# Quarters of the prompt memory's projection moved into the sequence mixers, and one normalisation moved behind the linear attention

**Trace summary.** The page is one execution under the profiler, slowest core; times in us unless marked ns, Lnnn a source line. Parts: engine busy times, 40 slices in busy tenths (PEclk is TensorE's granted clock), DMA queues, the critical chain, the costliest instruction groups (busy, mean ns, idle before and its releaser), DMA issues.

```text
span 1411.5 us, 23318 instructions
## 1 busy us (share of the span) xinstructions
PE 1375.7 (97%) x8148; PEld 1131.1 (80%) x8148; DVE 894.0 (63%) x1850; ACT 594.0 (42%) x1607; POOL 206.0 (15%) x330
## 2 busy tenths in 40 slices
PE   8999899999998999999999999999999999999999
PEld 6676767777775899999976677677778669999999
DVE  1337658888325878797423565688882258878964
ACT  2166647767215333320012766577761253333200
POOL 1001112221011222220000101211200121222200
PEclk9999989999989999999999998999998999999999
DMA  7331434443034344444433323444421353444442
GB/s 272 111 121 60 168 104 130 124 112 96 21 128 170 120 150 134 136 136 144 141 133 123 106 93 121 129 129 114 123 69 60 105 185 120 150 127 143 132 137 88
DMA packets 79718, 175.24 MB, mean 124 GB/s; under 512 B 11793, under 2 KB 46130, under 8 KB 78706
## 3 DMA queue, kind: packets, MB, share of 16 engines
q1 hardware_dynamic: 75952, 164.11, 36.5%
q0 software_dynamic: 3360, 9.18, 2.1%
q10 hardware_dynamic: 290, 0.45, 0.1%
HBM read 167.42 MB, written 6.29 MB: 123 GB/s over the span
## 4 chain that ended last, share of the span: by engine, by line
PE 62%; DVE 25%; ACT 9%; issue 3%; DMA 1%; SPq 1%; DVEq 0%
PE pair L517 13%; PE pair L877 8%; DVE area L1675 8%; PE pair L878 8%; PE pair L1149 8%; PE pair L992 5%; ACT area L1871 4%; PE bank L1149 3%; PE bank L913 2%; DVE area L1693 2%; DVE area L1699 2%; PE pair L884 2%; ACT area L1877 2%; PE pair L969 2%; DVE area L1691 2%
## 5 line engine op out<-in xcount | busy, mean ns | idle before, releaser
L517 PE MATMUL pair<-xg,slot 128*128 128x320 f32 x768 | 212.2, 434 | 3.0 <-DMA slot<-in_weights 2.2
L1544 DVE TENSOR_REDUCE small<-sq 128x8 f32<-128x512 f32 x256 | 168.1, 682 | 47.2 <-ACT sq L2110 45.4
L517 PEld LDWEIGHTS pair<-xg,slot 128*128 128x128 f32 x768 | 144.9, 190 | 65.9 <-issue 2.9
L2110 ACT ACTIVATE sq<-pair 128x512 f32<-128x512 f32 x256 | 152.3, 595 | 5.8 <-DVE small L1544 5.8
L1675 DVE TENSOR_TENSOR area<-slot 128x512 f32<-128x512 f32 (+1 forms) x128 | 85.4, 668 | 42.7 <-PE pair L1149 42.7
L1118 PE MATMUL pair<-sq,area 128*128 128x160 f32 x736 | 112.1, 301 | 0.1
L877 PE MATMUL pair<-wkq,area 128*128 128x288 f32 x320 | 107.6, 418 | 0.0
L1118 PEld LDWEIGHTS pair<-sq,area 128*128 128x128 f32 x736 | 102.8, 190 | 1.9 <-DVE area L1675 1.2
L878 PE MATMUL pair<-wkq,area 128*128 128x288 f32 x320 | 103.8, 406 | 0.0
L1871 ACT ACTIVATE area<-area 128x336 f32<-128x336 f32 (+6 forms) x114 | 62.1, 549 | 94.1 <-DVE area L1693 79.9
L2315 POOL DMA_INDIRECT krT<-in_cache_r,kr_rows x64 | 61.2, 956 | 223.8 <-PE pair L884 221.4
(11 more groups left out here) (456 smaller groups left out, 2700.9 us busy)
## 6 DMA issues: line engine op xcount, KB each, us to landing
slot<-in_weights SPq DMA_DIRECT2D x216, 512.0 KB, 3.6
area<-in_cache SPq DMA_DIRECT2D x160, 130.0 KB, 2.1
kept<-in_cache SPq DMA_DIRECT2D x96, 130.0 KB, 2.2
slot<-in_weights SPq DMA_DIRECT2D x18, 384.0 KB, 3.6
xg<-in_ssd_t SPq DMA_DIRECT2D x2, 1024.0 KB, 4.7
area<-in_ssd_n SPq DMA_DIRECT2D x2, 1024.0 KB, 11.6
hs_out<-area POOLq DMA_DIRECT2D x2, 1024.0 KB
x<-in_x SPq DMA_DIRECT2D x4, 320.0 KB, 6.4
```

The lines of the kernel that those rows point to most:

```text
L517: last = mm(out[:, 0:T], w[:, k, :], xg[:, k, :], start=(k == 0), stop=(k == KD - 1))
L1544: dve.tensor_reduce(ssk[:, t % 2, 8 * j:8 * j + 8], ksq[k % 3], AX.X, ALU.add).then_inc(V.fire(on["k_summed"]), 1)
L2110: f(ksq[k % 3].rearrange("p (a h) d -> p a h d", a=2), b4[:, :, :, NQ - at:NQ - at + 64], ACT.Square).then_inc(A.fire(on["key_free"]), 1)
```

**Timings so far.**

| | before |
|---|---|
| time, median of 3 (lowest to highest) | 1406.98 us (1404.48 to 1411.47) |
| the profiled execution's own time / its span | 1413.27 us / 1411.5 us |
| busy in the span: PE, DVE, ACT, POOL | 1375.7, 894.0, 594.0, 206.0 us |
| mean granted TensorE clock over the span | 0.976 |
| layer 0, prompt's attention on PE | 122.27 to 150.56 us |
| granted clock 164.04 to 176.23 us, 176.23 to 193.56 us | 0.72, 0.65 |
| granted clock in layer 1: 849.25 to 865.98, 865.98 to 878.59, 878.59 to 892.70 us | 0.80, 0.73, 0.83 |
| state space's sum of squares on PE (L778), layer 0 | starts at 176.23 us, 1.34 us |
| linear attention's first matmul on PE (L810), layer 0 | 177.51 us |
| cache attention's first matmul on PE (L877), layer 0 | 193.56 us |

**Reference program.**

```python
for l in range(2):
    mk, mv = mem_kv(mem_prompt, lp)          # prompt memory: 256 tokens x 1024
    xp, ... = trunk_layer(xp, ..., mla_attend_prompt, mk, mv, ...)     # 256 prompt tokens
    xs, ... = trunk_layer(xs, ..., attend_s (paged cache), cache_mem_k[l], cache_mem_v[l], ...)  # 8 samples x 8

def mem_kv(mem, lp):
    k = rms_norm((mem @ lp['mem_wk']).reshape(b, n, MEM_HEADS, MEM_HEAD_DIM), lp['mem_k_norm'])
    v = (mem @ lp['mem_wv']).reshape(b, n, MEM_HEADS, MEM_HEAD_DIM)

def trunk_layer(x, ...):
    h = rms_norm(x, norm_mix) @ w_in
    o_mla = mla_attend(...)                  # 8 heads
    o_ssd, ... = ssd_mixer(...)              # state space, 4 heads; ends in
                                             #   y = rms_norm(y * silu(z)) over 2 groups of 128
    o_gla, ... = gla_mixer(...)              # linear attention, 4 heads; ends in
                                             #   o = rms_norm(o) over 4 heads of 64, times silu(g)
    x = x + concat([o_mla, o_ssd, o_gla]) @ w_o
    x = x + mem_attend(rms_norm(x, norm_mem), mem_k, mem_v, lp)
    x = x + conv_ffn(...)
```

**Modification.** On PE, a quarter of part 1 instead of a half follows the scores of heads 1 to 4, the first half of part 2 goes in quarters to steps 8 and 9 of the prompt's attention, its second half before the third and the fourth transposed tile of `tokens_first`, the first half of part 3 between the two `yi` products of the state space mixer (the samples' states), and the second half behind them. ACT's copies move along: part 1 to step 5, part 4 to step 8, part 2 behind the token tiles, part 3 behind the exponential of `gek`. The sum of squares of the state space's output moves on PE from before the linear attention to the inside of `gla`, behind its last output product; its logarithm and exponential on ACT move behind the square of the linear attention's output, which now has rows 2 and 3 of `sq`; `ssd_out` on DVE moves behind the last state.

```diff
--- before.py
+++ after.py
@@ -648,10 +648,12 @@
                 for h in range(HEADS + 3):
                     if h < HEADS:
                         prompt_scores(l, h)
-                    if 1 <= h <= 6:
-                        memory_keys(l, (h + 1) // 2, range(0, 4) if h % 2 else range(4, KD))
+                    if 1 <= h <= 4:
+                        memory_keys(l, 1, quarter(h - 1))
                     if h == 7:
                         memory_keys(l, 4)
+                    if h in (8, 9):
+                        memory_keys(l, 2, quarter(h - 8))
                     if 0 <= h - 2 < HEADS:
                         prompt_values(l, h - 2)
                     if h >= 3:
@@ -666,6 +668,9 @@
                 for i in range(3):
                     last = mm(b[:, i * 132:(i + 1) * 132], misc[:, i * P:(i + 1) * P], pc(l, "wsel"), **F)
                 last.then_inc(banks.full("gate", l), 1)
+
+            def quarter(i):
+                return range(2 * i, 2 * i + 2)
 
             def tokens_first(l):
 
@@ -677,6 +682,8 @@
                     pe.transpose(b[0:TS, 2 * P:3 * P], gv[:, f - 4, TP:T], cc("ident")).then_inc(banks.full("tok", l, f), 1)
                 pe.wait_ge(*on["xu_ready"].at(l))
                 for f in range(4):
+                    if f >= 2:
+                        memory_keys(l, 2, quarter(f))
                     b = banks.open("mix", "tok", l, f)
                     pe.wait_ge(*banks.before("tok", l, f))
                     for i in range(2):
@@ -740,6 +747,8 @@
                 pe.wait_ge(*banks.emptied("h1", l))
                 pe.wait_ge(hT_in, 16 * (l + 1))
                 for g in range(2):
+                    if g:
+                        memory_keys(l, 3, range(0, 4))
                     b = banks.open("mix", "yi", l, g)
                     pe.wait_ge(*banks.before("yi", l, g))
                     mm(b[:, P:TP], h1[:, g, :], xu[:, 4 + g, P:TP], **F)
@@ -747,6 +756,7 @@
                         at = TP + NQ * s
                         last = mm(b[:, at:at + NQ], hT[:, g, s, :], xu[:, 4 + g, at:at + NQ], **F)
                     last.then_inc(banks.full("yi", l, g), 1)
+                memory_keys(l, 3, range(4, KD))
                 for g in range(2):
                     b = banks.open("mix", "y", l, g)
                     pe.wait_ge(*banks.before("y", l, g))
@@ -838,6 +848,7 @@
                         last = mm(out, gsb[:, s, :], qtm[:, hh::2, TP + NQ * s:TP + NQ * s + NQ],
                                   start=False, stop=(s == NB - 1))
                 last.then_inc(banks.full("o", l, 4), 1)
+                ssd_norm(l)
                 pe.wait_ge(*on["vm_ready"].at(l))
                 for half in range(2):
                     rows = slice(32 * half, 32 * half + 32)
@@ -855,7 +866,7 @@
                 for g in range(2):
                     b = banks.open("mix", "o_ss", l, g)
                     pe.wait_ge(*banks.before("o_ss", l, g))
-                    mm(b[:, 0:T], cc("blk64"), sq[:, g, :], **F).then_inc(banks.full("o_ss", l, g), 1)
+                    mm(b[:, 0:T], cc("blk64"), sq[:, 2 + g, :], **F).then_inc(banks.full("o_ss", l, g), 1)
 
             def cache_group(l, t):
 
@@ -1212,7 +1223,6 @@
                 gla_decay(l)
                 ssd(l)
                 gla_inputs(l)
-                ssd_norm(l)
                 gla(l)
                 gla_norm(l)
                 cache(l)
@@ -1520,7 +1530,6 @@
                             ALU.add).then_inc(V.free("dS", l, c), 1)
                         states(l, (c - 1) // 2, (c - 1) % 2)
                     dve.wait_ge(*V.last)
-                ssd_out(l)
                 dve.wait_ge(gsb_in, 16 * (l + 1))
                 TTO(gso, gsb, ge[:, TP + NQ - 1:T:NQ].unsqueeze(2).broadcast_to([P, NB, 64]), ALU.mult).then_inc(V.step(), 1)
                 dve.wait_ge(*V.last)
@@ -1530,6 +1539,7 @@
                     o = gso[:, 4 * half:4 * half + 4, :]
                     TTO(o, o, b[:, 0:256].rearrange("p (b v) -> p b v", b=4), ALU.add).then_inc(V.free("dSs", l, half), 1)
                 states(l, 1, 1)
+                ssd_out(l)
                 dve.wait_ge(*on["o_rs"].at(l))
                 for g in range(2):
                     STT(mix[:, 6 + g, :], osb[:, g, :], pc(l, "g_gla", g), qtm[:, g, :], ALU.mult, ALU.mult).then_inc(V.step(), 1)
@@ -2003,8 +2013,10 @@
                         copy(olat[:, h - 3, 0:TP], b[:, 0:TP]).then_inc(A.free("ol", l, h - 3), 1)
                     if h == 2:
                         zg_sigmoid(l, 1)
-                    if h in (2, 4, 6, 7):
-                        memory_keys(l, (h + 1) // 2)
+                    if h == 5:
+                        memory_keys(l, 1)
+                    if h == 8:
+                        memory_keys(l, 4)
 
             def token_tile(l, k):
 
@@ -2027,6 +2039,7 @@
                 act.wait_ge(*on["zg_done"].at(l, 2))
                 for k in range(4):
                     token_tile(l, k)
+                memory_keys(l, 2)
                 gla_decay(l)
                 act.wait_ge(*on["cs_diff"].at(l))
                 exp(wnd, wnd).then_inc(A.fire(on["wend_exp"]), 1)
@@ -2043,6 +2056,7 @@
                         copy(h1, b[:, :].rearrange("p (w c) -> p w c", w=4)).then_inc(A.free("h1", l), 1)
                 act.wait_ge(*on["g_diff"].at(l))
                 exp(gek, gek, scale=1.0 / 16).then_inc(A.fire(on["gek_ready"]), 1)
+                memory_keys(l, 3)
                 own_samples(l, bm, 256, "bm_ready")
                 act.wait_ge(hnat_in, 16 * (l + 1))
                 for g in range(2):
@@ -2053,12 +2067,6 @@
                 gla_keys(l)
                 act.wait_ge(*on["y_ready"].at(l))
                 f(sq[:, 0:2, :], ysb, ACT.Square).then_inc(A.fire(on["y_sq"]), 1)
-                for g in range(2):
-                    b = banks.of("y_ss", l, g)
-                    act.wait_ge(*banks.filled("y_ss", l, g))
-                    ln(ytmp[:, g, :], b[:, 0:T], 128).then_inc(A.free("y_ss", l, g), 1)
-                act.wait_ge(*A.last)
-                exp(ytmp, ytmp, scale=-0.5).then_inc(A.fire(on["y_rs"]), 1)
 
             def gla_decay(l):
                 b = banks.of("bc", l)
@@ -2082,7 +2090,13 @@
                     act.wait_ge(*banks.filled("o", l, c))
                     copy(osb[:, :, 64 * c:64 * c + 64], b[:, 0:P].rearrange("p (g t) -> p g t", g=2)).then_inc(A.free("o", l, c), 1)
                 act.wait_ge(*A.last)
-                f(sq[:, 0:2, :], osb, ACT.Square).then_inc(A.fire(on["o_sq"]), 1)
+                f(sq[:, 2:4, :], osb, ACT.Square).then_inc(A.fire(on["o_sq"]), 1)
+                for g in range(2):
+                    b = banks.of("y_ss", l, g)
+                    act.wait_ge(*banks.filled("y_ss", l, g))
+                    ln(ytmp[:, g, :], b[:, 0:T], 128).then_inc(A.free("y_ss", l, g), 1)
+                act.wait_ge(*A.last)
+                exp(ytmp, ytmp, scale=-0.5).then_inc(A.fire(on["y_rs"]), 1)
                 for g in range(2):
                     b = banks.of("o_ss", l, g)
                     act.wait_ge(*banks.filled("o_ss", l, g))
```

**After the run.** New time over old: 1.0287, so slower.

The changed kernel takes 1450.68 us (median of 4, 1441.54 to 1456.28) against 1405.73 us before (median of 4, 1397.27 to 1411.47): a ratio of 1.0287, 95% interval 1.0240 to 1.0335. It is slower by some 45 us, far above the range.

What follows compares the result with a forecast made beforehand. It took PE as the bound, with some 11 us of waits in both layers; about 0.8 us more per layer, 1 to 2 us in all, against 3 us gained from the clock, gave 1405.5 us, range 1398 to 1411 us.

Steps and rivals of the forecast that it cites:

- A new wait for ACT of about 1.5 us per layer: Ahead of the linear attention, PE ready near 175.5 us waits about 1.5 us for ACT's keys, there near 177 us.
- That a wait costs its own length: At the linear attention, the sum counted the wait for ACT's keys as about 1.5 us per layer.
- Dense fillers that may keep the clock up, 3 us in all: Behind the small matmuls, clock 0.72 and 0.65, fillers may keep it up for part of 30 us per layer: 3 us gained.
- The prompt's attention ends about 3 us earlier: Per layer 5.2 us of PE work leave the prompt's attention; it ends about 3 us earlier, with some 2 us more waiting.
- The state space's output products start 0.8 us earlier: In the state space mixer, output products start some 0.8 us earlier; about 2.4 us of the added work fall into waits.
- The strongest way to the other side, 1413 us: Fillers bring no clock, the thinner attention loses some, ACT's keys are late: 1413 us; slower by over 0.5% had chance 0.13.

**Why the prediction was wrong.**

**The main cause is a load that the moved work holds back, through the program of an engine that the diff does not touch.** SyncE issues the load of the samples' state space states (1 MB) behind the weights of the output products, and those go into slots that hold the prompt memory and its weights, which are free only when the last product on that memory (the second half of part 3) is done. The change moves this product from the prompt's attention into the state space mixer, so the weights' loads start at 171.43 instead of 142.24 us in layer 0, and the states' load behind them at 174.31 instead of 145.12 us. ACT needs the states for 16 scalings that stand ahead of the linear attention's keys, and waits 11.58 us; PE waits for those keys 15.45 us in layer 0 and 15.34 us in layer 1. With the weights' loads and all loads behind them held back as long in the kernel before, and nothing else changed, it took 1448.05 us, against 1450.68 us with the whole change (1405.73 us before). With only the states' loads put ahead of the weights, the changed kernel took 1426.64 us.

**Behind it lies a second wait, by the order of ACT's program.** ACT's copy of part 3 stands ahead of the samples' own tiles and of the scalings, so both wait until PE has done part 3. While the load is late this costs little: with the copy moved behind the scalings and the loads left late the kernel took 1444.91 us, 35 us above before measured beside it, against 45 us for the whole change, with intervals that overlap. Once the loads come first it ends last: 1426.64 us with the copy early, 1403.25 us with the copy late (before beside them: 1404.27 us). The two are not terms of a sum; the one that ends later hides the other, and one must take away both to be back at the time before (a ratio of 0.9979, 0.9940 to 1.0018).

**The loss is more than the waits, because of the clock.** In layer 0 the work from the end of the waiting to the cache attention is the same in all kernels. It takes 11.88 us at a granted clock of 1.00 with the loads first and the copy late, where no wait stands ahead of it, 20.54 us at 0.53 with the loads first alone, behind a wait of 3.76 us, and 21.49 us at 0.50 with the change, behind a wait of 15.45 us. The kernel before needs 17.33 us there at 0.65: it has no wait, and the clock still fell from 1.00 to 0.50 some 6 us into the stretch, so a wait is not the only thing after which it falls.

The changed kernel's 19.2 us in layer 0 (the cache attention starts at 212.80 instead of 193.56 us) are 15.45 us of waiting and 4.16 us of lower clock (21.49 less 17.33), less 0.37 us by which PE came earlier to the wait (175.86 against 176.23 us). Of the rest of the 40.6 us between the two spans, 18.7 us arise at the same place in layer 1 (the attention starts 18.92 us later there, the cache attention 37.62 us) and 3.0 us behind it, 2.4 us of these a wait for a load of the cache attention, which stands behind the same weights in SyncE's program.

The Trainium skill, page "TensorE: Matmul & The Clock Gate", section "What's actually happening", says that the throttled clock is the default and that activity releases it, with two levels of 1.2 and 2.4 GHz. The traces agree with the two levels; but PE's records cover all of the 21.49 us at 0.50, and that kind of busy, small matmuls of 16 to 512 columns, most of them on a part of the array, did not release it here.

The steps of the prediction, one by one:

- **A new wait for ACT of about 1.5 us per layer.** This is the step that failed. Place and direction were right: the linear attention's keys on ACT, behind the copy of part 3. But the sum took only ACT's own work behind part 3 (1.71, 4.76 and 1.45 us) and took the states' load to be there. With the load in time the wait was 3.76 us; with it late 15.45 us. Part 3 itself also ended later than summed, at 171.4 instead of 168.7 us.
- **That a wait costs its own length.** The sum added the 1.5 us and priced no clock behind them. The waits of 3.76 and 3.75 us cost 23.4 us in both layers (1426.64 less 1403.25 us), 7.5 us of it the waits themselves; the work behind took 8.66 us more in layer 0 and 9.61 us more in layer 1 by the two traces.
- **Dense fillers that may keep the clock up, 3 us in all.** This came true in part. Up to the wait in layer 0 they ran at 1.00 instead of the 0.72 before, and without the waits the linear attention ran at 1.00 too (11.88 instead of 17.33 us). But the clock is not held reliably: without the waits it was 0.72 beside part 3 in layer 1, and with the copy moved and the loads late 0.65 beside part 3 in layer 0, with the same program of PE. With the waits nothing was left of the gain. No run separates the fillers from the moved sum of squares.
- **The prompt's attention ends about 3 us earlier.** It ended at 150.17 instead of 150.56 us, and 0.32 us of these 0.39 us it had when it began (121.95 against 122.27 us). It was as long as before: 28.22 instead of 28.29 us. PE was busy for 23.22 instead of 25.52 us of it and idle for 5.0 instead of 2.8 us, 1.88 instead of 0.94 us of that for the first normalised scores. The granted clock between 129 and 133 us was 0.57 instead of 1.00. So what left the attention turned into waits and lower clock.
- **The state space's output products start 0.8 us earlier.** They started 1.9 us later (171.32 against 169.47 us), but without their former wait and at the full clock (0.92 instead of 1.53 us each), and PE was done with the mixer 0.4 us earlier.
- **The strongest way to the other side, 1413 us.** It named lost clock and ACT's late keys. With the load in time these two did cost, and more than priced: 1426.64 us. It had nothing of the load, and its 7 us were a sixth of the 45 us.

What stays open: without the two waits the change gains in layer 0 about 6 us up to the cache attention (187.62 against 193.56 us), yet the medians do not differ (1403.25 and 1404.27 us, single runs between 1397 and 1415 us). The traces show part of the answer. Counted from the start of the prompt's attention, this stretch gains 5.6 us in layer 0 (65.71 against 71.29 us) but only 1.1 us in layer 1 (70.65 against 71.74 us), with the clock at 0.72 beside part 3. The first loads of the cache attention, held behind the weights as the states were, cost PE 4.2 us of waiting instead of 0.2 us. And the traced run of the kernel before is one of its longer ones (span 1411.5 us): its output projection in layer 0 ran at 0.56 from 381 to 395 us, where the other trace has 1.00, and no run ties that to the change. Single runs point the same way: at a mean granted clock of 0.988 the kernel before took 1397.24 and 1397.63 us, the changed one without the two waits 1403.11 and 1403.38 us, so it has a higher clock on the median and loses about as much elsewhere. Where all of that is lost is not shown. The moved sum of squares was not tried alone.

**What to carry to other kernels.**

When work moves, list what is released at its end: not only its result, but also the buffers that it reads, the loads that refill them, and every load that stands behind those in the issuing engine's program. Read the timeline and the waits of the queue that issues loads before pricing a move; here, in the kernel before, six weight loads start at 142.24 us, when the last product on the memory ends, with the states' load right behind them at 145.12 us, and these rows would have told it. And place the copy of a product out of its bank where the product is sure to be done: a copy that stands too early holds all that the engine has to do behind it.

The Trainium skill, page "Trainium Architecture — The Big Picture", section "Inside one NeuronCore", says that each engine has its own instruction stream and that the engines meet only in semaphores. The traces agree: SyncE stood 55.9 us in one wait for a weight slot, and ACT 6.43 us in one wait for a filled bank, with ready work behind both.

**What the runs showed of the hardware.**

- A wait of 3.76 us on PE was followed by 20.54 us at a granted clock of 0.53 (changed kernel, the states' loads first), in a stretch that ran at 1.00 for 11.88 us when nothing was waited for (the copy of part 3 late too). Small matmuls, back to back by the records, did not bring the clock back. In the kernel before the clock fell among them with no wait ahead: 1.00 from 176.23 to 181.35 us, 0.50 from 182.73 to 193.56 us.
- The clock also fell in the prompt's attention: PE was idle for 1.88 us where it had been for 0.94 us, with less dense work around it (busy for 4.59 instead of 6.05 of the 7 us from 122 to 129 us), and the granted clock was 0.57 in the 4 us that followed.
- The same program of PE does not get the same clock each time: the stretch with the moved part 3 ran at 1.00 in layer 0 of the changed kernel (12.21 us), and at 0.65 (14.68 us) in layer 0 of the kernel that differs from it only in the place of ACT's copy.
